# Modulation vectors: a third ahead of the first mixer, two thirds in pieces during the second mixer's attention

**Trace summary.** The page is one execution under the profiler, slowest core; times in us unless marked ns, Lnnn a source line. Parts: engine busy times, 40 slices in busy tenths (PEclk is TensorE's granted clock), DMA queues, the critical chain, the costliest instruction groups (busy, mean ns, idle before and its releaser), DMA issues.

```text
span 7201.3 us, 75829 instructions; the slowest of 8 cores (7099.9 to 7201.3 us)
## 1 busy us (share of the span) xinstructions
PE 4869.0 (68%) x23494; PEld 2310.2 (32%) x23494; DVE 3081.9 (43%) x5063; ACT 2137.5 (30%) x3371; POOL 445.4 (6%) x483
## 2 busy tenths in 40 slices
PE   0105777657658888989666677767667767767776
PEld 0103333333323333444332333333333333333332
DVE  3444545565543323211244444444434444444444
ACT  0012564546627777811031111111111111111111
POOL 0000000000000000011001101011010101011010
PEclk9999878778879999999878888888878888888888
DMA  7553123322210001076527995897987987999895
GB/s 199 185 192 113 49 64 85 91 55 71 79 33 6 17 16 13 5 72 63 100 60 123 152 152 104 133 146 120 145 144 124 155 145 122 139 157 156 139 142 128
DMA packets 524737, 755.88 MB, mean 105 GB/s; under 512 B 134640, under 2 KB 448496, under 8 KB 511856
## 3 DMA queue, kind: packets, MB, share of 16 engines
q0 software_dynamic: 469040, 531.03, 48.1%
q1 hardware_dynamic: 54976, 216.19, 9.1%
HBM read 1210.70 MB, written 12.87 MB: 170 GB/s over the span
## 4 chain that ended last, share of the span: by engine, by line
PE 53%; DMA 14%; issue 13%; DVE 12%; ACT 6%; DVEq 1%; PEldq 1%; ACTq 0%; POOLq 0%; PEld 0%; POOL 0%; SPq 0%
PE psum L1454 13%; PE psum L481 9%; DMA idle<-e_bias 8%; PE psum L1408 7%; DMA arena<-w_ada 4%; PE psum L925 3%; PE psum L927 3%; PE psum L912 3%; PE psum L1016 3%; PE psum L1437 2%; DVE arena L438 2%; PE psum L1390 2%; DVE arena L1441 2%; ACT arena L436 2%; DVE arena L367 2%
## 5 line engine op out<-in xcount | busy, mean ns | idle before, releaser
L481 PE MATMUL psum<-arena 128*128 128x512 bf16 (+1 forms) x3648 | 920.7, 415 | 239.1 <-DVE arena L554 100.5
L1454 PE MATMUL psum<-arena 128*128 128x512 bf16 x4192 | 976.2, 394 | 14.8 <-DVE arena L1458 6.6
L1458 DVE TENSOR_TENSOR arena<-arena,psum 128x512 f32<-128x512 f32 x1120 | 760.4, 687 | 239.8 <-PE psum L1454 238.9
L1408 PE MATMUL psum<-arena 128*128 128x512 bf16 x3040 | 706.1, 394 | 13.1 <-ACT arena L1393 10.2
L1390 PE MATMUL psum<-arena 128*128 128x128 bf16 x1520 | 176.0, 306 | 745.5 <-issue 443.6
L1412 ACT ACT_TABLE_LOAD x92 | 118.0, 1283 | 1763.4 <-PE psum L1408 1763.4
L915 ACT ACTIVATE arena<-psum 128x512 bf16<-128x512 f32 x1024 | 603.4, 597 | 99.7 <-PE psum L912 53.2
L481 PEld LDWEIGHTS psum<-arena 128*128 128x128 bf16 (+1 forms) x3648 | 382.1, 107 | 732.1 <-issue 396.8
L1454 PEld LDWEIGHTS psum<-arena 128*128 128x128 bf16 x4192 | 421.4, 101 | 557.4 <-issue 104.9
L925 PE MATMUL psum<-arena 128*128 128x512 bf16 x1024 | 404.5, 395 | 100.0 <-ACT arena L915 99.8
L1437 PE MATMUL psum<-arena 128*128 128x512 bf16 x1520 | 395.3, 420 | 69.6 <-DVE arena L1426 69.5
(11 more groups left out here) (175 smaller groups left out, 5329.5 us busy)
## 6 DMA issues: line engine op xcount, KB each, us to landing
arena<-w POOLq DMA_DIRECT2D x192, 2048.0 KB, 26.8
arena<-w_ada SPq DMA_DIRECT2D x128, 768.0 KB, 4.9
arena<-xr SPq DMA_DIRECT2D x78, 1024.0 KB, 5.1
arena<-w_in POOLq DMA_DIRECT2D x15, 2048.0 KB, 19.5
arena<-w_in POOLq DMA_DIRECT2D x32, 512.0 KB, 6.5
arena<-xr SPq DMA_DIRECT2D x16, 512.0 KB, 5.0
arena<-tabB SPq DMA_DIRECT2D x64, 128.0 KB, 2.0
arena<-w_b_up POOLq DMA_DIRECT2D x16, 512.0 KB, 7.6
```

What stands on the lines that cost most here:

```text
L481: ins = e.matmul(po[0:n, :], lhsT=hT_ap[:, k, 0:n], rhs=wv[:, k, :], start=(k == 0), stop=(k == 15))
L1408: ins = e.matmul(pbank(bank), lhsT=xgT[g][:, k, :], rhs=wv_[:, k, :], start=(k == 0), stop=(k == 15))
L1454: ins = e.matmul(pbank(b), lhsT=sel[:, j * 128:(j + 1) * 128], rhs=y_[:, cs], start=(n_ == 0), stop=(n_ == len(parts) - 1))
L1458: P.op("dve", lambda e, b=b, j=j, cs=cs: e.tensor_tensor(out=x1[:, j, cs], in0=x1[:, j, cs], in1=pbank(b), op=ALU.add), reads=[PB[b]], wri ...
```

**Old kernel.**

- time, median of 3 (lowest to highest): 7193.91 us (7189.96 to 7209.19)
- the profiled execution: its time, its span: 7202.82 us, 7201.3 us
- busy over the span: PE, DVE, ACT, POOL: 4869.0, 3081.9, 2137.5, 445.4 us
- the page's slices 1 to 3 of 40 (180 us each), PE: 0, 1, 0 tenths
- the same slices, DVE: 3, 4, 4 tenths
- the same slices, DMA rate: 199, 185, 192 GB/s
- chain that ended last, by engine: PE 53%, DMA 14%, issue 13%, DVE 12%, ACT 6%
- its part on loads of `w_ada`: 4%

**Task.**

```python
c_act = jax.nn.silu(c)
mod = c_act @ w_ada[l] + b_ada[l]                 # (B, 6D), w_ada is 2048 x 12288 f32
sh1, sc1, gt1, sh2, sc2, gt2 = jnp.split(mod[:, None, :], N_MOD, axis=-1)
h = rmsnorm(x, g_attn[l]) * (1.0 + sc1) + sh1
proj = h @ w_in[l]
y_a = mixer_a(proj[..., :o1]) @ w_a_up[l]         # dilated window attention
y_b = mixer_b(...) @ w_b_up[l]                    # grouped-query attention over all keys
merged = gates[..., :D_MODEL] * y_a + gates[..., D_MODEL:] * y_b
x = x + gt1 * (merged @ w_out[l])
h2 = rmsnorm(x, g_ffn[l]) * (1.0 + sc2) + sh2
x = x + gt2 * moe(h2, ...)
return rmsnorm(x, g_final)
```

**Modification.** The first 4,096 columns (`sh1`, `sc1`) are computed first, in pieces of 2,048 columns through four staging buffers. The loads and normalisation of the first two own tiles are issued before that, and the own tiles follow with nothing between them, each tile's first part two tiles ahead of its second. The other 8,192 columns are cut into 16 groups of 512 columns, each accumulated over 16 pieces of 128 x 512; the 256 pieces are spread over the 1,024 steps of mixer B's attention, through two staging buffers and two accumulators. A finished group is summed on TensorE (four single-column matmuls, PSUM bank 6, which the query projection uses too) at a step whose number is a multiple of 14.

```diff
-    def mod_chunk(half, k, pc):
...
-    def mod_finish(half):
...
-    for k in range(16):
-        for pc in range(4):
-            mod_chunk(0, k, pc)
-    mod_finish(0)
...
+    acc = V(BIG, [128, 4096], F32)
     t_acc = T("acc")
+    stg = [V(BIG + 16384 + i * 8192, [128, 2048], F32) for i in range(4)]
...
+    def mod_part(bufs, bufs_t, a, a_t, k, col0, n):
+        i = stg_i[0] % len(bufs)
         stg_i[0] += 1
+        st = bufs[i]
+        P.dma("sp", "dx", st, w_ada[k * 128:(k + 1) * 128, col0:col0 + n], writes=[bufs_t[i]])
         if k == 0:
...
+            P.op("dve", lambda e: e.scalar_tensor_tensor(out=a, in0=st, scalar=c_act[:, k:k + 1], in1=a, op0=ALU.mult,
+                                                         op1=ALU.add),
+                 reads=[bufs_t[i], t_cact], writes=[a_t])
+
+    def mod_sum(a, a_t, c0, n, bank):
+        pm = pbank(bank)
 
         def f(e):
             ins = None
+            for j in range(n):
+                ins = e.matmul(pm[:, j:j + 1], lhsT=a[:, j * 128:(j + 1) * 128], rhs=ones_f[:, 0:1],
                                start=True, stop=True)
             return ins
+        P.op("pe", f, reads=[a_t, t_const], writes=[PB[bank]])
+        P.op("dve", lambda e: e.tensor_tensor(out=modT[:, c0:c0 + n], in0=pm[:, 0:n], in1=bada_pl[:, c0:c0 + n],
+                                              op=ALU.add),
+             reads=[PB[bank], t_const], writes=[t_modT])
...
+    def mod_first():
+        for k in range(16):
+            for pc in range(2):
+                mod_part(stg, stg_t, acc[:, pc * 2048:(pc + 1) * 2048], t_acc, k, pc * 2048, 2048)
+        mod_sum(acc, t_acc, 0, 32, 7)
...
+    own_a1 = [produce_a1(xr[1024 + j * 128:1024 + (j + 1) * 128, :], 128) for j in range(2)]
+    mod_first()
     for j in range(8):
-        produce(xr[1024 + j * 128:1024 + (j + 1) * 128, :], 128, hT_own[:, :, j * 128:(j + 1) * 128], hto_t[j])
-        mod_h2_step(8)
+        produce_a2(own_a1[j], hT_own[:, :, j * 128:(j + 1) * 128], hto_t[j])
+        if j + 2 < 8:
+            own_a1.append(produce_a1(xr[1024 + (j + 2) * 128:1024 + (j + 3) * 128, :], 128))
...
+    late_stg = [V(206336 + i * 2048, [128, 512], F32) for i in range(2)]
+    late_acc = [V(206336 + 4096, [128, 512], F32), V(EPB + 2048, [128, 512], F32)]
...
+    def late_parts(upto, sums):
+        while late[0] < min(upto, 256) and late[0] // 16 < late[1] + 2:
+            cc, k = late[0] // 16, late[0] % 16
+            mod_part(late_stg, late_stg_t, late_acc[cc % 2], late_acc_t[cc % 2], k, 4096 + cc * 512, 512)
+            late[0] += 1
+        if sums and late[1] < late[0] // 16:
+            cc = late[1]
+            mod_sum(late_acc[cc % 2], late_acc_t[cc % 2], 32 + cc * 4, 4, 6)
+            late[1] += 1
...
             issue_PV(si)
+            late_parts((kvh * 256 + si + 1) * 256 // 1000, si % 14 == 0)
             if si % 14 == 7 and inter_ops:
                 inter_ops.pop(0)()
...
+    while late[1] < 16:
+        late_parts(256, True)
+    late_all = late_stg_t + late_acc_t
+    P.op("dve", lambda e: e.scalar_tensor_tensor(out=A2, in0=modT[:, 64:80], scalar=1.0, in1=gffn,
+                                                 op0=ALU.add, op1=ALU.mult),
+         reads=[t_modT, t_const], writes=[t_A2])
```

More of the change, by code:

```diff
@@ L346, in w_cols @@
         return w[:, c0:c0 + n].rearrange("(k p) n -> p k n", p=128)
-    ACC = BIG
-    STG = BIG + 24576
-    acc = V(ACC, [128, 6144], F32)
+    acc = V(BIG, [128, 4096], F32)
     t_acc = T("acc")
-    stg_t = [T("stg0"), T("stg1")]
+    stg = [V(BIG + 16384 + i * 8192, [128, 2048], F32) for i in range(4)]
+    stg_t = [T("stg%d" % i) for i in range(4)]
     stg_i = [0]
-    def mod_chunk(half, k, pc):
-        i = stg_i[0] % 2
+    def mod_part(bufs, bufs_t, a, a_t, k, col0, n):
+        i = stg_i[0] % len(bufs)
@@ L357, in mod_chunk @@
         stg_i[0] += 1
[L358 to L361, removed]
+        st = bufs[i]
+        P.dma("sp", "dx", st, w_ada[k * 128:(k + 1) * 128, col0:col0 + n], writes=[bufs_t[i]])
         if k == 0:
-            P.op("dve", lambda e, a=a, st=st: e.tensor_scalar(out=a, in0=st, scalar1=c_act[:, 0:1], scalar2=None,
-                                                                op0=ALU.mult),
-                 reads=[stg_t[i], t_cact], writes=[t_acc])
-        else:
-            P.op("dve", lambda e, a=a, st=st, k=k: e.scalar_tensor_tensor(out=a, in0=st, scalar=c_act[:, k:k + 1],
-                                                                          in1=a, op0=ALU.mult, op1=ALU.add),
-                 reads=[stg_t[i], t_cact], writes=[t_acc])
@@ L371, in mod_finish @@
-    def mod_finish(half):
-        pm = pbank(7)
+            P.op("dve", lambda e: e.tensor_scalar(out=a, in0=st, scalar1=c_act[:, 0:1], scalar2=None, op0=ALU.mult),
+                 reads=[bufs_t[i], t_cact], writes=[a_t])
+        else:
+            P.op("dve", lambda e: e.scalar_tensor_tensor(out=a, in0=st, scalar=c_act[:, k:k + 1], in1=a, op0=ALU.mult,
+                                                         op1=ALU.add),
+                 reads=[bufs_t[i], t_cact], writes=[a_t])
+    def mod_sum(a, a_t, c0, n, bank):
+        pm = pbank(bank)
@@ L374, in f @@
         def f(e):
             ins = None
-            for j in range(48):
-                ins = e.matmul(pm[:, j:j + 1], lhsT=acc[:, j * 128:(j + 1) * 128], rhs=ones_f[:, 0:1],
+            for j in range(n):
+                ins = e.matmul(pm[:, j:j + 1], lhsT=a[:, j * 128:(j + 1) * 128], rhs=ones_f[:, 0:1],
                                start=True, stop=True)
             return ins
[L380 to L383, removed]
@@ L385, in build_nc @@
-    for k in range(16):
-        for pc in range(4):
-            mod_chunk(0, k, pc)
-    mod_finish(0)
-    P.op("dve", lambda e: e.scalar_tensor_tensor(out=A1, in0=modT[:, 16:32], scalar=1.0, in1=gattn,
-                                                 op0=ALU.add, op1=ALU.mult),
-         reads=[t_modT, t_const], writes=[t_A1])
+        P.op("pe", f, reads=[a_t, t_const], writes=[PB[bank]])
+        P.op("dve", lambda e: e.tensor_tensor(out=modT[:, c0:c0 + n], in0=pm[:, 0:n], in1=bada_pl[:, c0:c0 + n],
+                                              op=ALU.add),
+             reads=[PB[bank], t_const], writes=[t_modT])
@@ L392, in build_nc @@
     B1 = modT[:, 0:16]
     B2 = modT[:, 48:64]
[L395 to L409, removed]
+    def mod_first():
[3 more added lines that the diff above has]
+        mod_sum(acc, t_acc, 0, 32, 7)
+        P.op("dve", lambda e: e.scalar_tensor_tensor(out=A1, in0=modT[:, 16:32], scalar=1.0, in1=gattn,
+                                                     op0=ALU.add, op1=ALU.mult),
+             reads=[t_modT, t_const], writes=[t_A1])
@@ L876, in build_nc @@
     alias(t_ob, xt_t + xn_t + htt_t)
+    late_stg = [V(206336 + i * 2048, [128, 512], F32) for i in range(2)]
+    late_acc = [V(206336 + 4096, [128, 512], F32), V(EPB + 2048, [128, 512], F32)]
+    late_stg_t = [T("lstg0"), T("lstg1")]
+    late_acc_t = [T("lacc0"), T("lacc1")]
+    alias(late_stg_t + [late_acc_t[0]], prev_kv_tiles)
+    alias([late_acc_t[1]], [ring_t[2]])
+    late = [0, 0]
+    def late_parts(upto, sums):
[7 more added lines that the diff above has]
+            late[1] += 1
     def q_tiles(kvh):
@@ L956, in build_nc @@
         attn(kvh, q_tiles(kvh + 1) if kvh + 1 < 4 else None)
+    while late[1] < 16:
+        late_parts(256, True)
+    late_all = late_stg_t + late_acc_t
+    P.op("dve", lambda e: e.scalar_tensor_tensor(out=A2, in0=modT[:, 64:80], scalar=1.0, in1=gffn,
+                                                 op0=ALU.add, op1=ALU.mult),
+         reads=[t_modT, t_const], writes=[t_A2])
     ring_n[0] = 3
     ring_i[0] = 0
-    alias([ring_t[2]], t_qbs[0] + ptb_t + [t_epb])
+    alias([ring_t[2]], t_qbs[0] + ptb_t + [t_epb] + late_all)
     alias([ring_t[1]], t_qbs[1])
@@ L974, in build_nc @@
     tmpf = V(EX + 16384, [128, 2048], F32); t_tmpf = T("tmpf")
-    alias([t_gt1b, t_a2b, t_b2b, t_tmpf], t_kb + t_vb)
+    alias([t_gt1b, t_a2b, t_b2b, t_tmpf], t_kb + t_vb + late_all)
     def bcast_row(src_pl, src_t, dst, dst_t, b0, ones=ones_f, ones_t=t_const):
```

**Forecast.** The prediction took one serial prefix, not TensorE, to bound the kernel ahead of the first mixer. The first projection 367 us earlier, less 51 us for sums and waits, nets 316 us: 6878 us, range 6835 to 6930.

**Effect.** Faster: a run takes 4.4% less time than it did.

The changed kernel took 0.956 of the time before, 95% interval [0.947, 0.965]: 6853.12, 6863.98 and 6925.53 us against 7189.96 to 7209.19 us. The ratio leaves out a slow run of each kernel, at 7157.06 us (the cores of one die at a lower granted clock; the median with it is 6894.75 us) and at 7668.68 us before. The profiled execution has a span of 6851.6 us against 7201.3 us, 349.7 us less. All eight cores show it: their mean span went from 7157.6 to 6815.1 us.

A forecast was written before the change was run, and what follows sets the result against it.

The forecast's parts named there:

- The first third: Before the first mixer: loading a third of the columns first (33.5 MB) brings the sums from 274 to an estimated 185 us.
- Eight own tiles: After the first sums, without w_ada between them: about 8 us a tile, 65 us; first projection near 265 us.
- Nothing later waits for absolute time: After the first projection: its start 367 us earlier reaches the end of the kernel.
- The small pieces: Second mixer's attention: 256 pieces, each about a third of 1.8 us, fit VectorE's idle time, 160 us off the path.
- The sums: In TensorE's order in the second mixer's attention: 64 blocks cost 27 us, plus 24 us of waiting.
- the feared wait: Second mixer's attention: TensorE waits for a sum's last piece on VectorE, perhaps 1.5 us at each of 16, 24 us.
- The strongest rival: TensorE stands about 23 us at each of 16 sums, eating all 367 us and more: 7220 us; chance of slower 0.02.
- 367 - 51 = 316 us: Whole kernel: first projection 367 us earlier, less 51 us given back to the sums, nets 316 us.

**Why the prediction was right, and which terms were off.**

The prediction, 6878 us with a range of 6835 to 6930, held: three runs gave 6853 to 6926 us, and the measured ratio of 0.956 of 7193.91 us is 6877 us. Its mechanism held too. That the two totals agree to 1 us is luck: added up in the profiled executions, the terms give 342.5 us where 316 us was predicted, and the other two runs were 11 and 72 us slower than the profiled one.

- **Main cause.** The kernel's start was a serial prefix in which TensorE had next to nothing to do (busy for 56 of 632 us) until all of `w_ada` had been read, its second half in turn with the own tiles. The first projection moved from 623 to 238 us (mean of the cores) and the first score of mixer B's attention from 2143.7 to 1767.7 us, 376 us earlier. With all of `w_ada` put back ahead of the own tiles, but in the new order and through the new buffers, the first score came at 1978.0 us: deferring two thirds is worth 210 us there (186 us net, behind the attention that pays for it), and the order and the buffers, with sums that run under the loads, are worth the other 166 us.
- **The first third, predicted to be in by 185 us, was in by 168 us.** The mis-sized term was the rate that four buffers reach; 185 us was an estimate between that of two buffers (204 us) and an unknown limit. With four buffers the DMA share reached 1.04 at 301 GB/s, weights' loads included, against 0.74 at 241 GB/s before. With two buffers of the same size the sums started at 194.5 us, 26 us later. The trace of the kernel with all vectors ahead shows 335 to 338 GB/s at a share of 1.00 once `w_ada` loads alone, on all eight cores at once. The Trainium skill, page "DMA: Bandwidth & Descriptors", section "Measured (HBM→SBUF, 128 partitions, SWDGE, issued from GpSimd)", gives about 358 GB/s a core when both cores that share a memory stream. The trace lies 6% under that.
- **Eight own tiles, predicted at 8 us each and 65 us to the first projection, took 8.72 us each and 56 us.** The prediction let the first projection wait for all eight tiles. It needs only the first tile and stands behind the last tile's transposes on TensorE, so it does not wait for the last two tiles' VectorE passes. That gain is partly bookkeeping: TensorE stands idle for 5 us right behind it, and of the 384 us at the first projection 376 us are left at the first score. The lookahead of two tiles, not sized in the prediction, is worth 14 us: without it a tile takes 10.94 us.
- **Nothing later waits for absolute time: right, as far as it shows.** From the attention's last score to the end the kernel took 4120.3 us before and 4124.4 us after; other versions with the same code there took up to 4147.1 us, so less than some 25 us cannot be told.
- **The small pieces, predicted at 160 us of VectorE work off the path, fit.** A piece takes 0.75 us, not a third of 1.8 us, so VectorE works 183 us more in the attention, and it still stands 166 us waiting for `w_ada` there. With the pieces but no late sums the attention took 897.1 us on five cores, and with neither pieces nor sums 896.9 to 897.4 us on five cores (before: 893.6 us on all). Its rows in the changed kernel (busy us, mean ns, then idle before and releaser):

```profile
L363 DVE SCALAR_TENSOR_TENSOR arena<-arena 128x512 f32<-128x512 f32 x240 | 179.9, 749 | 172.8 <-DMA arena<-w_ada 166.0 <-DVE arena L360 0.5
```

- **The sums, predicted at 27 us of work and 24 us of waiting, cost 23 us in all.** Both terms of the sum were mis-sized, and this is the largest miss. With the sums the attention took 920 us, on the four cores of the changed kernel that agree; with the sums alone left out it took 897 us, on five. TensorE's rows for them in the changed kernel's attention (weight loads, then matmuls):

```profile
L373 PEld LDWEIGHTS psum<-arena 128*128 128x128 f32 x128 | 17.3, 200 | 8.5 <-issue 6.8
...
L373 PE MATMUL psum<-arena 128*128 128x1 f32 x128 | 16.3, 248 | 4.9 <-DVE arena L363 4.1 <-DVE arena L899 0.8
```

  The work is 16.3 us, not 27: a block costs 16.3/64 = 0.25 us there, where 0.43 us was read from the prefix. TensorE's matmuls stand idle for 4.9 us before them: 4.1 us, at 3 sums, is the feared wait for a piece on VectorE, and 0.8 us is for the PSUM bank that the query projection uses too. (The weight loads' 8.5 us run beside the matmuls and do not add up with this.) Work and idle time make 21.2 us of the 23. The two small buffers kept up: a 256 KB piece landed 2.7 us after issue (median), and one is wanted about every 3.6 us (923 us for 256 pieces).
- **The strongest rival**, TensorE standing 23 us at each of 16 sums, did not happen: 23/16 = 1.4 us each.

The terms then read: 376 us gained by the first score, 29.4 us lost in the attention, 4.1 us behind it, 342.5 us in the cores' mean, where 367 - 51 = 316 us was predicted; the gain was 9 us and the cost 22 us off, both to the good side. Of the 29.4 us, 23 us are the sums, some 3 us come with the lower granted clock of four cores, and 3.5 us are there without pieces and sums too; these last stay open.

**What to carry to other kernels.**

Ask of every value computed in a serial prefix when it is first needed: here four of six vectors had over 2 ms of slack (the prefix ended at 0.63 ms, the attention at 3.04 ms), and their loads and VectorE work fitted into a stretch bound by TensorE at no cost that shows, while the work left on TensorE's in-order list was paid for in full. But separate the deferral from what is rebuilt beside it: loads in one stream through four buffers, instead of in turn with other work through two, and sums under the loads brought 44% of the gain at the first score with nothing deferred. Take marks behind a pipeline's fill, not at its first instruction, since a first matmul can start before the engine's next input is ready.

**What the runs showed of the hardware.**

- Two 1 MB loads in flight, each issued when VectorE frees its buffer, ran at 261 GB/s (DMA share 0.84) with some of the weights' loads beside them and at 267 GB/s (0.79) without; four ran at 301 GB/s (1.04) with weights' loads beside them and at 337 GB/s (1.00) without. A single load then takes 13 and 9.5 us in the chain instead of 5.4 us, at a higher rate in total: its length says how many share the engines, not how fast they are.
- The same single-column f32 matmul took 13.78/32 = 0.43 us a block in the prefix, where TensorE had been idle for 168 us, and 0.25 us a block amid the attention. The record gives a granted clock of 1.00 for both stretches, but its 1.00 in the prefix is doubtful. Right behind those sums 32 transposes of 128 x 128 took 3.45 us, 1.73 us for 16, at a recorded 1.00; 16 took 1.86 us at 193 us, where the record says 0.50 (1.2 GHz), and 1.06 us at 305 us, in busier work, where it says 1.00 (2.4 GHz). So half the clock in the prefix is a likely cause, which no run isolates; a price read in an idle stretch did not carry over.
- Two of eight cores lost 27 us of a 897 us attention to a lower granted clock (0.80 against 0.93 in the first 230 us; 0.13 of 230 us is 30 us), more than all 16 sums cost. One such core (924 us without the sums) would have hidden the effect of the sums, and the mean over the cores (904.8 us) some of it; the clock by stretch and core shows it.
